# Group norm's weight and bias as four ScalarE activations, bonus and gate as two 128x512 VectorE operations, in a newly searched order of pieces

**Profile.** How to read it: one execution, slowest core, us unless ns; L and a number is a source line. 1 busy time by engine, 2 the same in 40 slices (tenths; PEclk the granted TensorE clock), 3 DMA queues, 4 the chain that set the end, 5 groups by cost and what they waited for, 6 DMA issues and landing times.

```text
span 1008.8 us, 28803 instructions; the slowest of 8 cores (998.8 to 1008.8 us)
## 1 busy us (share of the span) xinstructions
PE 916.4 (91%) x11824; PEld 533.4 (53%) x11824; DVE 631.4 (63%) x1306; ACT 542.4 (54%) x1100; POOL 177.9 (18%) x247
## 2 busy tenths in 40 slices
PE   2589888999899999997889899999999999999997
PEld 1347666766666666674545444444444444444443
DVE  3776999998989979898736443334333253333457
ACT  3678979787867978876547222321223122413235
POOL 0321625333453353233100000000000000000000
PEclk9899999999999999999889999999999999999999
DMA  8773122220420231104545732212214112100114
GB/s 245 217 219 95 51 75 91 65 86 13 147 78 23 76 118 55 47 27 168 190 147 188 242 119 84 84 58 89 84 35 150 47 63 84 63 1 22 66 63 187
DMA packets 38315, 99.94 MB, mean 99 GB/s; under 512 B 5372, under 2 KB 15514, under 8 KB 38170
## 3 DMA queue, kind: packets, MB, share of 16 engines
q1 hardware_dynamic: 38186, 98.11, 30.4%
HBM read 78.71 MB, written 19.85 MB: 98 GB/s over the span
## 4 chain that ended last, share of the span: by engine, by line
PE 62%; DVE 12%; DMA 9%; issue 8%; ACT 6%; POOL 1%; SPq 1%; DVEq 0%; ACTq 0%; POOLq 0%
PE ps L1096 22%; PE ps L1076 21%; PE ps L877 5%; PE ps L1057 3%; DMA stgm<-w_down 3%; DMA stgw<-w_in 2%; DMA stgm<-w_up 1%; DMA stgp<-pool_w 1%; PE ps L834 1%; DVE QB L1245 1%; PE ps L970 1%; PE ps L958 1%; PE ps L951 1%; DVE T L1268 1%; ACT TMP L1463 1%
## 5 line engine op out<-in xcount | busy, mean ns | idle before, releaser
L1096 PE MATMUL ps<-WDN,actT 128*128 128x512 bf16 x1024 | 229.1, 381 | 3.6 <-ACT WDN L1431 3.6
L1076 PE MATMUL ps<-H2T,WUP 128*128 128x512 bf16 x1024 | 230.9, 381 | 0.0
L1533 ACT ACTIVATE rl<-ps 128x512 bf16<-128x512 f32 x128 | 74.8, 595 | 260.1 <-PE ps L1076 137.3
L1096 PEld LDWEIGHTS ps<-WDN,actT 128*128 128x128 bf16 x1024 | 100.3, 98 | 124.8 <-issue 6.0
L1076 PEld LDWEIGHTS ps<-H2T,WUP 128*128 128x128 bf16 x1024 | 99.6, 98 | 118.7 <-issue 2.2
L1300 DVE TENSOR_TENSOR actT<-rl 128x512 bf16<-128x512 bf16 x128 | 52.3, 422 | 156.0 <-PE ps L1096 108.2
L1314 DVE SCALAR_TENSOR_TENSOR X<-ps,rs,X 128x512 f32<-128x512 f32 x128 | 93.3, 748 | 89.2 <-PE ps L1096 89.2
L877 PE MATMUL ps<-hT,WIN 128*128 128x257 bf16 x896 | 122.0, 285 | 14.9 <-DVE hT L1153 5.3
L877 PEld LDWEIGHTS ps<-hT,WIN 128*128 128x128 bf16 x896 | 86.4, 101 | 41.3 <-issue 11.4
L1463 ACT ACTIVATE TMP<-ps,pder 128x256 f32<-128x256 f32 x112 | 52.6, 475 | 35.3 <-PE ps L877 34.7
L1245 DVE TENSOR_TENSOR QB<-ps,QB 128x512 bf16<-128x512 f32 x80 | 54.6, 683 | 24.3 <-PE ps L970 24.0
(11 more groups left out here) (262 smaller groups left out, 1611.7 us busy)
## 6 DMA issues: line engine op xcount, KB each, us to landing
stgm<-w_up SPq DMA_DIRECT2D x32, 512.0 KB, 3.8
stgm<-w_down SPq DMA_DIRECT2D x32, 512.0 KB, 4.1
stgw<-w_in SPq DMA_DIRECT2D x9, 1024.0 KB, 11.4
xin<-x SPq DMA_DIRECT2D x16, 512.0 KB, 5.1
xo<-x SPq DMA_DIRECT2D x16, 512.0 KB, 4.4
x<-xo SPq DMA_DIRECT2D x16, 512.0 KB, 5.3
X<-x SPq DMA_DIRECT2D x16, 512.0 KB, 6.4
y<-X SPq DMA_DIRECT2D x16, 512.0 KB, 2.6
```

Of the source, the lines that this page charges most:

```text
L1076: o = pe.matmul(pb[:, :], lhsT=WUP[fb % 2][:, c, fc * 128:(fc + 1) * 128], rhs=H2T[g][:, c, :], start=(c == 0), stop=(c == 7))
L1096: o = pe.matmul(pb[:, :], lhsT=actT[:, fc, k * 128:(k + 1) * 128], rhs=WDN[fb % 2][:, fc, dh * 512:(dh + 1) * 512], start=(fc == 0), stop= ...
L1533: act.activation(out=rl[o % 2][:, :], in_=PS[B.bank(p)][:, :], func=AF.Relu)._wait_ge(*PE_UP.at(o, "p")).then_inc(ACT_UP.sem, 1)
```

**Old kernel.**

| what | value |
| --- | --- |
| three runs | 1013.62, 1011.12, 1012.62 us |
| the profiled execution's own time | 1010.4 us |
| its span on the slowest core (all cores) | 1008.8 us (998.8 to 1008.8) |
| TensorE busy | 916.4 us (91%) |
| VectorE busy | 631.4 us (63%) |
| ScalarE busy | 542.4 us (54%) |
| GpSimd busy | 177.9 us (18%) |
| granted TensorE clock, mean of each core | 0.978 to 0.989 |

**Task.**

```python
mu = jnp.mean(y, axis=-1, keepdims=True)
var = jnp.mean(jnp.square(y - mu), axis=-1, keepdims=True)
y = ((y - mu) * lax.rsqrt(var + GN_EPS)).reshape(B, T, RWKV_W) * ln_x_g + ln_x_b
bonus = jnp.sum(r * k * r_k, axis=-1, keepdims=True) * v
y = (y + bonus.reshape(B, T, RWKV_W)) * g
...
mix = jnp.concatenate([pool_out, rwkv_out], axis=-1).astype(x.dtype) @ w_out
x = x + mix.astype(x.dtype)
```

**Patch.** ScalarE gets a piece `gfin`: four activations, one for each group, that multiply `T1` by the weight and add the bias in place. VectorE's `gfin` becomes two operations over all 512 columns: `T1 + Cb`, once the fourth activation is done, and `T1 * gate`. `RUN`, the order of pieces, is replaced on all engines in the mixer part and in the MLP; the pieces of the other kinds are as before. The lists are shown by their first lines.

```diff
@@ -419,7 +419,7 @@
 
         ACT_SQ = steps("act_sq", ["sq"]); PE_BN = steps("pe_bn", ["bn"]); DVE_CB = steps("dve_cb", ["cb"])
         PE_VAR = steps("pe_var", ["v"]); ACT_VAR = steps("act_var", ["ln", "rs"]); DVE_VAR = steps("dve_var", ["t1"])
-        PE_GATE = steps("pe_gate", ["g"]); DVE_FIN = steps("dve_fin", [f"{k}{hp}" for hp in range(4) for k in "sg"])
+        PE_GATE = steps("pe_gate", ["g"]); ACT_FIN = steps("act_fin", [f"a{hp}" for hp in range(4)]); DVE_FIN = steps("dve_fin", ["s", "g3"])
         PE_OUT = steps("pe_out", ["o0", "o1"]); DVE_OUT = steps("dve_out", ["o0", "o1"]); ACT_OUT = steps("act_out", ["sq"])
         DVE_RS = steps("dve_rs", ["ms", "rs"]); DVE_END = steps("dve_end", ["mr", "c0", "c1", "c2", "c3"]); PE_END = steps("pe_end", ["t0", "t1", "t2", "t3"])
 
...
@@ -457,59 +457,58 @@
-                norm*2 s_tok wo norm wo*2 s_kk u s_tok*4 norm u*3 s_tr s_pool wo*3 norm wo s_st2 wo norm*2 out u s_st2 norm u s_st2 u out norm s_st2 out s_st2 out u norm out u norm*2 s_st2 norm u out
...
+                norm*2 s_tok wo norm s_kk u*2 s_tok wo s_tok*3 wo s_tr s_pool wo u wo norm wo u wo norm*2 s_st2*2 wo out u*2 norm s_st2 out norm out s_st2 norm out s_st2 u*2 out norm u*2 norm s_st2
...
@@ -1261,14 +1260,12 @@
                     dve.tensor_tensor(out=T1[:], in0=h4(PS[B.bank(("y", i))][:, :]), in1=h4(Sq[:]), op=ALU.mult)._wait_ge(*ACT_VAR.at(i, "rs")).then_inc(DVE_VAR.sem, 1)
                 elif kind == "gfin":
                     pb = h4(PS[B.bank(p)][:, :])
-                    dve.wait_ge(*DVE_VAR.at(i, "t1"))
+                    dve.wait_ge(*DVE_CB.at(i, "cb"))
+                    dve.tensor_tensor(out=T1[:], in0=T1[:], in1=Cb[i % 2][:], op=ALU.add)._wait_ge(*ACT_FIN.at(i, "a3")).then_inc(DVE_FIN.sem, 1)
                     if i >= 2:
                         dve.wait_ge(*PE_OUT.at(i - 2, "o1"))
-                    for hp in range(4):
-                        dve.scalar_tensor_tensor(out=T1[:, hp, :], in0=T1[:, hp, :], scalar=LNG8(hp), in1=Cb[i % 2][:, hp, :], op0=ALU.mult, op1=ALU.add)._wait_ge(*DVE_CB.at(i, "cb")).then_inc(DVE_FIN.sem, 1)
-                        if hp == 0:
-                            dve.wait_ge(*PE_GATE.at(i, "g"))
-                        dve.scalar_tensor_tensor(out=mixT[i % 2][:, hp, :], in0=T1[:, hp, :], scalar=LNBc(hp), in1=pb[:, hp, :], op0=ALU.add, op1=ALU.mult)._wait_ge(*DVE_FIN.at(i, f"s{hp}")).then_inc(DVE_FIN.sem, 1)
+                    dve.wait_ge(*PE_GATE.at(i, "g"))
+                    dve.tensor_tensor(out=mixT[i % 2][:], in0=T1[:], in1=pb, op=ALU.mult)._wait_ge(*DVE_FIN.at(i, "s")).then_inc(DVE_FIN.sem, 1)
                 elif kind == "out":
                     for dh in range(2):
                         ds = slice(dh * 512, (dh + 1) * 512)
@@ -1511,6 +1508,9 @@
                 elif kind == "gvar":
                     act.activation(out=Sq[:], in_=PS[B.bank(p)][:, :], func=AF.Ln, bias=epsc[:, 1:2])._wait_ge(*PE_VAR.at(i, "v")).then_inc(ACT_VAR.sem, 1)
                     act.activation(out=Sq[:], in_=Sq[:], func=AF.Exp, scale=-0.5)._wait_ge(*ACT_VAR.at(i, "ln")).then_inc(ACT_VAR.sem, 1)
+                elif kind == "gfin":
+                    for hp in range(4):
+                        act.activation(out=T1[:, hp, :], in_=T1[:, hp, :], func=AF.Identity, scale=LNG8(hp), bias=LNBc(hp))._wait_ge(*DVE_VAR.at(i, "t1")).then_inc(ACT_FIN.sem, 1)
                 elif kind == "out":
                     if i:
                         act.wait_ge(*ACT_OUT.at(i - 1, "sq"))
```

More of the change, by code:

```diff
@@ L459, in build_program @@
             "SP": """
-                norm*2 s_tok wo norm wo*2 s_kk u s_tok*4 norm u*3 s_tr s_pool wo*3 norm wo s_st2 wo norm*2 out u s_st2 norm u s_st2 u out norm s_st2 out s_st2 out u norm out u norm*2 s_st2 norm u out
-                u s_st2 norm u out u out norm out u s_st2 norm u out s_gn out plt w0 u out xl w0 xl w0 xl w0 xl w0 xl w0 xl w0*2 out w0 xl w0 xl w0 xl w0 out w0 xl w0 out w0 out xl*3 lw*2 fin w0 xl*2
-                lw xl lw*22 gf lw*23 y*17
+                norm*2 s_tok wo norm s_kk u*2 s_tok wo s_tok*3 wo s_tr s_pool wo u wo norm wo u wo norm*2 s_st2*2 wo out u*2 norm s_st2 out norm out s_st2 norm out s_st2 u*2 out norm u*2 norm s_st2
@@ L463, in build_program @@
+                out norm out s_st2 u*2 norm out norm out u out s_gn u norm*2 out s_st2 out u plt u w0 xl w0 xl w0*2 xl w0 xl w0 xl w0 xl w0 xl w0 xl w0 xl w0 out w0 out w0 out w0 xl w0 xl lw out lw xl
+                w0 lw fin xl gf lw*3 xl lw xl lw xl lw*40 y*17
             """,
             "PE": """
-                norm*2 ts*2 sig ts*5 sig ts kk ts sig kk sig ts*3 kk ts*2 u*2 s_norm kk s_tok*3 tr norm s_tok amat norm band neu s_tok x neu ts*2 neu s_tr u*2 neu s_pool sig ts sig neu s_lora ts sig
@@ L466, in build_program @@
-                ts*2 neu kk tr ts sa sig ts*3 amat m ts kk neu x mixp neu ts neu ts sa kk m ts neu band neu norm gvar gbn u norm x mixp neu kk u ts*2 amat sa neu m tr band neu gfin x neu ts sa gbn ts
-                neu sig m sig out kk neu sig x ts*2 neu ts sig amat kk ts neu tr mixp gvar ts*3 neu sa kk ts m gfin neu x ts sa neu gbn m neu out kk ts norm*2 neu gvar u x amat ts sa neu ts u gfin tr
-                ts*2 m neu sig x neu gbn sig ts sa neu sig m neu sig out kk ts gvar x neu band ts*2 sa amat kk ts*4 neu m neu ts x neu mixp gfin neu sa gbn kk m gvar neu out ts neu norm kk norm tr u
@@ L469, in build_program @@
-                ts*2 x amat u ts neu tr sa ts s_pmix m neu sig gbn band x sig gfin sig*2 sa neu m kk neu out neu ts*2 neu ts gvar ts*2 amat kk ts neu x tr sa gbn ts m ts neu x ts neu mixp sa kk gfin
-                neu m out neu norm ts x gvar norm neu kk ts sa u ts u amat ts neu ts tr m gbn band neu x sig gfin sig sa neu m sig*2 out gvar ts*2 neu kk neu x amat ts*2 neu ts neu kk tr sa ts gbn ts
-                neu m gfin x ts neu sa ts kk mixp m kk ts neu out norm gvar norm neu x ts neu ts u sa amat m neu u ts tr band neu x gbn sa sig gfin ts m neu sig*3 neu x kk neu out ts gvar ts neu ts*3
@@ L472, in build_program @@
-                sa amat kk ts*2 tr m ts neu mixp x neu gfin ts sa kk neu ts m neu norm kk out gvar neu norm u neu x amat sa u ts tr gbn ts neu m ts x band neu sig gbn sa ts sig s_yT neu sig*2 gfin m
-                neu kk out ts*2 neu x gvar ts neu ts*3 amat kk ts sa neu ts*2 m gbn neu ts x tr sa plt gfin kk m neu out neu kk neu*2 gvar x mixp sa amat gfin neu m neu s_out x gbn h2 sa neu m neu out
-                neu*2 tr amat x h2 gvar gbn tr sa h2 m h2 neu x neu sa gfin up out h2 neu m neu up neu up gvar neu x up h2 sa ups up m gbn h2 x sa h2 m gfin gvar up out gfin up*2 h2 fin out up*2 h2*2
@@ L475, in build_program @@
-                dn*2 h2*2 dn*2 up*2 h2 up*2 h2 up*2 h2 dn*3 up*6 dn h2 up*3 dn up dn*2 up*2 dn up*6 dn*2 up*2 dn*2 up*2 ups up*2 dn up dn up dn up dn up*5 dn up dn*2 up dn up dns up*5 dn up dn up dn
-                up dn up*5 dn up*2 dn up dn*2 up*5 dn*2 ups up*4 dn*2 up*4 dn*2 dns up*2 dn*2 up*6 dn*3 ups up*2 dn up*8 dn*3 up*2 dn up*2 dns up*2 dn up*2 dn*3 up*6 dns dn up*2 xs dn up*2 dn*2 up*6
-                dn up dn*3 up*5 dn*4
+                norm*2 ts*4 sig*2 ts*3 kk sig*2 ts*2 kk ts*3 s_norm ts kk ts u*2 kk s_tok band s_tok*3 amat norm neu s_tok norm gbn neu s_tr ts tr ts*2 u sig*2 neu ts*3 s_pool x neu s_lora neu kk ts
@@ new lines, in build_program @@
+                neu ts tr sa ts kk ts m sig*2 ts x u kk gbn amat ts neu sa mixp band neu m ts neu norm ts neu x gvar norm neu kk ts*2 neu u sa u tr m mixp amat ts x neu band sig ts sa neu sig gfin neu
+                m sig*2 out kk ts x ts neu gvar neu ts*2 neu ts*2 sa kk amat m neu ts kk ts tr x neu gfin sa neu m mixp out ts*2 norm x neu norm gbn kk neu ts u neu gvar amat sa ts gbn neu m tr u x
+                gfin ts neu s_pmix ts sig sa neu sig*2 out sig neu m band ts kk ts neu ts gvar tr ts*2 x amat kk neu*2 ts gfin sa ts m neu x ts neu gbn sa neu kk ts neu out mixp m neu kk gvar ts x
@@ new lines, in build_program @@
+                norm*2 amat sa u tr ts u ts neu gfin ts neu m sig ts x neu sig gbn sig sa neu sig m neu kk out tr gvar x ts*3 neu band amat sa mixp neu kk ts gbn ts m ts neu ts x ts neu gfin kk ts sa
+                out ts norm*2 neu m neu kk u*2 neu ts gvar ts tr x band amat sa sig*2 m neu ts x neu sig ts sa neu gbn sig gfin m neu kk out neu gvar ts*4 x neu ts*2 kk amat ts sa neu ts tr m neu x ts
+                kk gfin ts sa neu mixp m neu norm gvar out kk norm neu u ts*2 x neu ts amat gbn*2 sa tr m neu u neu x sig neu band ts sa gfin neu m sig out sig ts sig ts neu ts kk amat x neu ts neu
@@ new lines, in build_program @@
+                gvar ts*2 tr kk sa ts*3 neu m mixp x neu gbn gfin sa kk ts neu gbn out norm neu m norm kk u ts x neu gvar ts amat sa ts tr m ts neu x ts neu u sa neu sig gfin neu m s_yT sig*2 out kk
```

(62 more changed lines are left out.)

**Predicted.** No engine alone was taken as the limit between 100 and 470 us; fixed orders hand waits between engines. Counting 4 us of TensorE's idle time and nothing in the MLP gave 1008.5 us, between 999 and 1018.

**Effect.** Run time stayed within half a per cent, down by 0.43%.

The changed kernel took 1006.13 us (median of 19 runs), and the kernel before, on the same chips, 1011.12 us (19 runs). The ratio is 0.9957, with a 95% interval of 0.9943 to 0.9972: faster by 0.43%, or 4.3 us. It leaves out the few runs, here and in the experiments, in which the cores of a die show a lower granted clock and the time is some per cent longer, so it is not quite the ratio of the two medians. The profiled execution took 1005.44 us, with spans of 994.9 to 1003.9 us over the cores (998.8 to 1008.8 before).

The account below looks back on a forecast made before the run.

Parts of the forecast that it names:

- the time would fall by about 4 us: Whole kernel: 4 us counted from TensorE's idle time in the mixer stage, nothing in the MLP; 1008.5 us predicted.
- scatter of a few microseconds: Whole kernel: the new order of pieces was counted only as an uncertainty of a few us.
- VectorE's old operations stood on the path: Mixer stage: the removed operations hold 2.5% and 1.9% of the chain between 200 and 330 us, about 20 us over the stage.
- a third of TensorE's idle 31.9 us could come back: Between 100 and 470 us: at most a third of TensorE's idle time returns; 4 us counted.
- VectorE saves 1.3 us a tile: Group norm's end: eight operations of about 2.5 us become two of 1.2 us, saving 21 us over 16 tiles.
- ScalarE pays 1 to 1.2 us a tile: Group norm's end: four 128x128 activations at 0.25 to 0.3 us each, 16 to 19 us in all.
- ScalarE had room in its idle time: Between 100 and 470 us: the activations' 16 to 19 us stand against 66 us of ScalarE's idle time.
- The strongest way to the other side: ScalarE's in-order queue delays other pieces 1.2 us per tile and the order meets unforeseen waits: 1017 us; slower had chance 0.25.

**Why the prediction was right in direction and size, and where its steps failed.**

What was measured against the kernel before, by operations and order, as ratios and, at about 1010 us, in microseconds:

| operations of the group norm's end | order of before | new order |
| --- | --- | --- |
| eight on VectorE | 1 | 1.0059 (+6.0 us) |
| two on VectorE, weight and bias left out | 0.9986 (-1.4 us) | 0.9922 (-7.9 us) |
| two on VectorE, four on ScalarE | 1.0165 (+16.7 us), 1.0116 (+11.7 us) with ScalarE's pieces later | 0.9957 (-4.3 us), the change |

**The main cause.** The gain belongs to the operations and the order together. The new order alone is 0.59% slower than the kernel before: TensorE's matmuls then wait 11.3 us on the slowest core, and 9.0 to 11.7 us over all cores, for the eight-operation end of the group norm. In the changed kernel those waits are 0.4 us. On that order VectorE's relief is worth 1.0059 - 0.9922 = 1.37%, or 14 us, and the activations take about 3.5 us of it back. The 4.3 us that are left are what was measured. What in the new order makes it 6.5 us better than the old one once VectorE's end is short (0.9922 against 0.9986) was not isolated.

**That the time would fall by about 4 us.** It was forecast at 4.1 us (1012.62 to 1008.5) and measured at 4.3 us, to 1006.13 us, since the kernel before stood at 1011.12 us beside it. That the size came so near was luck: the sum took VectorE's old operations for a part of the path and the new order for scatter of a few microseconds. The runs show other terms in its place: +6.0 us for the new order with the old operations, -14 us for VectorE's relief on it, and +3.5 us for ScalarE's activations.

**That VectorE's old operations stood on the path, with about 20 us of the chain over the stage, and a third of TensorE's idle 31.9 us could come back.** This step failed. With these operations shortened and nothing else changed the kernel gained 1.4 us, with zero inside the interval. VectorE was busy 9.1 us less between 100 and 470 us, and TensorE 0.6 us more. A link of the chain says who came last and not by how much. In the changed kernel TensorE has no less idle time either: 92.0 us in the median of the cores before and after (89.5 us with VectorE's operations alone shortened; these are single executions). Within the new order it does follow the operations: 98.3 us with the long end, 92.0 us in the changed kernel, 87.7 us without the activations. TensorE's recorded busy time makes up the rest, with medians of 912.8 us before and 909.3 us after for the same matmuls; what shortens it was not isolated.

**VectorE saves 1.3 us a tile.** It went from about 2.5 to 1.32 us, so 1.2 us saved; the pair was sized at 1.2 us. This step held, within 0.1 us.

**ScalarE pays 1 to 1.2 us a tile.** This step was sized too low, by about a third to a half. It pays 1.54 us, 385 ns for each activation from start to start, against an estimate of 0.25 to 0.3 us that was scaled down from an activation of 128x256 at 421 ns with an immediate scale. The new ones read weight and bias from two columns and are busy 489 ns in the mean at half the width. The work was thus moved at a loss: 25 us on ScalarE for about 19 us off VectorE. The Trainium skill states in "ScalarE: Activation LUTs", section "What ACT_TABLE_LOAD costs", that an activation with immediate scale and bias takes 186 ns + 0.833 ns per element of a partition, that each column operand adds about 93 ns, and that neighbours overlap by about 93 ns. For 128 elements and two columns that gives 479 ns, and 386 ns from start to start, as an estimate from that page; the trace agrees with a median of 484 ns and with 385 ns.

**That ScalarE had room in its idle time.** This held for the new order alone, at about 3.5 us for 25 us of work. In the order of before the same activations cost 18 us (1.0165 against 0.9986), and 13 us when put later in ScalarE's queue. About 8 us of the 18 stand in TensorE's lower granted clock, as an estimate (0.975 against 0.984 in the kernel before).

**The strongest way to the other side, 1017 us through ScalarE's in-order queue.** It did not happen, but the danger is real, and larger than it was sized. With only ScalarE's new pieces moved forward the kernel took 1020.42 us, 1.24% more than the change and 0.81% more than the kernel before, where 1017 us stood for 0.4% more. ScalarE stood 16.0 us in 10 waits for `T1`, and TensorE's granted clock between 100 and 560 us was 0.965 in place of 0.98 in the median of the cores, which makes part of the loss. The changed kernel escaped it because the new order leaves these pieces 0.7 to 10.3 us behind the start of `T1`'s operation, and 1.7 to 10.2 us, counted from the first activation, ahead of VectorE's sum: it waits 0.3 us there.

**What to carry to other kernels.**

When engines run fixed lists and three of them are 82 to 91% busy, the price of an operation is a property of the order: here 1.2 us less per tile on VectorE was worth 1.4 us in all in the old order and 14 us in the new one. Judge a change of operations and a change of order by all four combinations; an order fitted to one set of operations can be slower than the old one with the other. A piece handed to another engine wants its place in that queue well behind its input and well ahead of its reader, and its cost taken from a row with the same kind of operands and not scaled by width.

**What the runs showed of the hardware.**

A narrow activation saves little, and a column operand can cost more than the width gives back: the 128x128 form with scale and bias from columns is busy 489 ns in the mean, while the 128x256 form with a scale from a column and its input in PSUM is busy 472 ns and the 128x256 form with an immediate scale 411 to 419 ns, all in the kernel after. With immediates at both widths the one 128x128 activation of this kernel took 331 ns. Joining four pairs of 128x128 operations of VectorE into two of 128x512 cut the time from about 2.5 to 1.32 us for the same elements; the two also leave the weight and the bias to another engine, but the count of passes over the elements is the same. TensorE's granted clock is not the same in all kernels with the same matmuls: as a mean over cores and runs it is 0.984 in the kernel before and 0.975 with the changed operations in the old order, which makes about 8 us of TensorE's busy time, as an estimate.
